# Block 0's expert rows in a mixer kernel: V rows gathered two quarters later, weighted three quarters later, in 33 parts instead of 28

### What does this kernel compute?

```python
def dsa_mix(q, k, v, q_idx, k_idx, w_idx):              # attention of the mixer, 4 blocks of 128 queries
    ...
        I = jnp.einsum('bqh,bqhs->bqs', wb, jax.nn.relu(s)) * idx_scale
        _, sel = lax.top_k(I, topk)                      # 128 of up to 512 keys
    ...
    merged = jax.nn.sigmoid(ga) * (ya @ w_a[l]) + jax.nn.sigmoid(gb) * (yb @ w_b[l])
    x = x + g1[:, None] * (merged @ w_out[l])

def peer_ffn(h, wq, subkeys, u, vtab):
    qry = (hf @ wq).reshape(T, PEER_HEADS, 2, PEER_DKEY // 2)
    sc = jnp.einsum('thpd,hpnd->thpn', qry, subkeys)
    ...                                                  # top 16 of each half, top 16 of their 256 sums
    gates = jax.nn.softmax(top_s, axis=-1)
    ...
        a = jax.nn.gelu(jnp.einsum('td,thkd->thk', xb, u[eb]), approximate=False)
        return jnp.einsum('thk,thkd->td', gb * a, vtab[eb])
```

### What does the change do?

Block 0's work is numbered by steps q. At step q, GpSimd gathers U quarter q and V quarter q-6 (before: V quarter q-4), VectorE takes the dot products of U quarter q, and TensorE adds V quarter q-7 (before: q-4). The steps 4 to 21 stand beside the top-k and attention of blocks 1 to 3 (four beside each top-k, two in each attention, where four were), 22 and 23 in `ya_wa`, 24 and 25 in `yb_wb`, 26 to 29 in the output product, 30 to 38 in the queries. Finding a head's experts (`find0`) and normalising its gates (`weigh0`) become two parts at different steps. The product buffer becomes two, the spread matrix three. The first 11 small loads have four buffers, two of them in XR and FQ. The load of the subkeys for blocks 1 to 3 is moved behind the second query weight. Block 0's last sum (`finish_first`) follows the first two heads' dot products of the bulk.

```diff
+    QUARTERS0 = 4 * PH
+    V_LAG, ADD_LAG = 6, 7
+    TOPK_HOOK = {b: [4 + 6 * (b - 1) + n for n in range(4)] for b in LATER}
+    HEAD_HOOK = {b: {2: 8 + 6 * (b - 1), 5: 9 + 6 * (b - 1)} for b in LATER}
+    YA_HOOK, YB_HOOK = {3: 22, 7: 23}, {3: 24, 7: 25}
+    OUT_HOOK = [26, 27, 28, 29]
+    QUERY_HOOK = list(range(30, QUARTERS0 + ADD_LAG))
...
-    FIRST_ROWS = [("u", 0, k) for k in range(PK)]
-    for head in range(1, PH):
-        for quarter in range(4):
-            FIRST_ROWS += [("u", head, 4 * quarter + k) for k in range(4)]
-            FIRST_ROWS += [("v", head - 1, 4 * quarter + k) for k in range(4)]
-    FIRST_ROWS += [("v", PH - 1, k) for k in range(PK)]
+    FIRST_ROWS = []
+    for q in range(QUARTERS0 + V_LAG):
+        if q < QUARTERS0:
+            FIRST_ROWS += [("u", q // 4, 4 * (q % 4) + k) for k in range(4)]
+        if q >= V_LAG:
+            FIRST_ROWS += [("v", (q - V_LAG) // 4, 4 * ((q - V_LAG) % 4) + k) for k in range(4)]
...
-        w_small = [WR[:, 2048 * s:2048 * s + 2048] for s in range(2)]
+        w_small = [WR[:, 0:2048], WR[:, 2048:4096], XR[:, 0:2048], FQ[:, 0:2048]]
...
+            lane_of.append(len(lane_of) % (4 if len(small) <= 11 else 2))
...
-                if name == "wout_1":
+                if name == "wq_1":
                     sp.wait_ge(filled, fills[("ybT", NB - 1)] + 1)
+                    sp.wait_ge(v0_used, PK * 5)
                     sp.dma_start(skT, peer_subkeys).then_inc(sk_in, 16)
...
-            for head in range(PH):
-                pool.wait_ge(route0_done, head + 1)
-                for quarter in range(4):
-                    gather_u0(head, quarter)
-                    if head:
-                        gather_v0(head - 1, quarter)
-            for quarter in range(4):
-                gather_v0(PH - 1, quarter)
+            for q in range(QUARTERS0 + V_LAG):
+                if q < QUARTERS0:
+                    if q % 4 == 0:
+                        pool.wait_ge(route0_done, q // 4 + 1)
+                    gather_u0(q // 4, q % 4)
+                if q >= V_LAG:
+                    gather_v0((q - V_LAG) // 4, (q - V_LAG) % 4)
...
+            def hook(q):                     # ScalarE
+                unit, part = q // 4, q % 4
+                if part == 0 and 1 <= unit <= PH:
+                    gelu0(unit - 1)
+                if part == 1 and 1 <= unit <= PH:
+                    take_spread(unit - 1)
+                if part == 2 and 1 <= unit < PH - 1:
+                    gates_exp(unit + 2)
+                if part == 3 and 1 <= unit < PH - 1:
+                    take_turn(unit + 1)
...
+            def hook(q):                     # VectorE
+                unit, part = q // 4, q % 4
+                if q < QUARTERS0:
+                    dots_quarter(unit, part)
+                if part == 0 and 1 <= unit <= PH:
+                    weights0(unit - 1)
+                if part == 1 and 1 <= unit < PH - 1:
+                    dve.wait_ge(u0_used, PK * unit + 8)
+                    find0(unit + 1)
+                if part == 2 and 1 <= unit < PH - 1:
+                    weigh0(unit + 1)
...
             for b in LATER:
                 h2_block(b, x2[:, b - 1, :], h2[:, b - 1, :])
+            for q in OUT_HOOK[3:] + QUERY_HOOK[0:3]:
+                hook(q)
```

More of the change, by code:

```diff
@@ L121, in plan_heads @@
             plan(("pT", b, h), "A")
-            if b and h == 0:
-                plan_turn(2 * b + 1)
             if h:
                 plan(("yb", b, h - 1), "V")
+            if b and h in HEAD_HOOK[b]:
+                plan_hook(HEAD_HOOK[b][h])
             if b == 0 and h in FIRST_GATES:
@@ L158, in hybrid_hgrn2_dsa_peer_kernel @@
             plan(("I", b, h), "A")
-        plan_turn(2 * b)
-        for key in BESIDE[b]:
+        for quarter, key in enumerate(BESIDE[b]):
             plan(key, "A")
-        plan(("spread", 2 * b - 1), "A")
+            plan_hook(TOPK_HOOK[b][quarter])
         plan_heads(b)
-        plan(("spread", 2 * b), "A")
     for j in range(KD):
         plan(("ya_wa", j), "V")
-    plan(("spread", PH - 1), "A")
+        if j in YA_HOOK:
+            plan_hook(YA_HOOK[j])
     for b in LATER:
@@ L171, in hybrid_hgrn2_dsa_peer_kernel @@
         plan(("yb_wb", j), "V")
+        if j in YB_HOOK:
+            plan_hook(YB_HOOK[j])
     for n in range(4):
@@ L332, in hybrid_hgrn2_dsa_peer_kernel @@
         w_loaded = [sem(f"w_loaded{s}") for s in range(NW)]
-        small_loaded = [sem(f"small_loaded{s}") for s in range(2)]
+        small_loaded = [sem(f"small_loaded{s}") for s in range(4)]
         ada_in = [sem(f"ada_in{s}") for s in range(2)]
@@ L441, in hybrid_hgrn2_dsa_peer_kernel, with small_used @@
             small_tile(f"wq_{n}", 18 + n, ("qry", 2 * n + 1))
-        def small_used(eng, place_of):
-            eng.wait_ge(filled, fills[list(small.values())[place_of][2]] + 1)
+        def small_used(eng, i):
+            last = [m for m in range(i) if lane_of[m] == lane_of[i]][-1:]
+            if last:
+                eng.wait_ge(filled, fills[list(small.values())[last[0]][2]] + 1)
         def small_weights(eng, name, n=256):
             i = small[name][0]
-            eng.wait_ge(small_loaded[i % 2], 16 * (i // 2 + 1))
-            return w_small[i % 2][:, 0:KD * min(n, 256)].rearrange("p (k n) -> p k n", n=n)
+            lane = lane_of[i]
+            eng.wait_ge(small_loaded[lane], 16 * lane_of[:i + 1].count(lane))
+            return w_small[lane][:, 0:KD * min(n, 256)].rearrange("p (k n) -> p k n", n=n)
         def wait_tile_used(eng, name):
@@ L527, in _ @@
                     sp.dma_start(skT0, peer_subkeys).then_inc(sk0_in, 16)
-                if i >= 2:
-                    small_used(sp, i - 2)
+                lane = lane_of[i]
+                if i == 2:
+                    sp.wait_ge(filled, fills[("mT", 1)] + 1)
+                small_used(sp, i)
                 if name == "ik":
-                    sp.dma_start(w_small[i % 2][:, 0:KD * P], w_ik).then_inc(small_loaded[i % 2], 16)
+                    sp.dma_start(w_small[lane][:, 0:KD * P], w_ik).then_inc(small_loaded[lane], 16)
                 else:
-                    sp.dma_start(w_small[i % 2], w_packed[number]).then_inc(small_loaded[i % 2], 16)
+                    sp.dma_start(w_small[lane], w_packed[number]).then_inc(small_loaded[lane], 16)
                 if name == "wb_0":
@@ L797, in beside @@
             def beside(b):
-                for key in BESIDE[b]:
+                for quarter, key in enumerate(BESIDE[b]):
                     take(key, (m1 if key[0] == "ga" else m2)[:, key[1], :], lambda ps: ps[:, 0:TG])
+                    if b:
+                        hook(TOPK_HOOK[b][quarter])
             def exp_row(b, h):
@@ L814, in gates_exp @@
                 nc.scalar.activation(g_now[:, :], g_now[:, :], ACT.Exp).then_inc(route_x, 1)
-            def exp0(head):
-                if head < PH:
-                    gates_exp(head + 1)
             def take_turn(head):
-                if head < PH:
-                    take(("turn", head), ei_v[:, head * PK:(head + 1) * PK], lambda ps: ps[:, 0:PK])
+                take(("turn", head), ei_v[:, head * PK:(head + 1) * PK], lambda ps: ps[:, 0:PK])
             def gelu0(head):
@@ L827, in gelu0 @@
                     act.wait_ge(products0_set, head)
-                nc.scalar.activation(aw0[:, PK:2 * PK], aw0[:, 0:PK], ACT.Gelu).then_inc(gelu0_ready, 1)
+                nc.scalar.activation(aw0[:, 0:PK], products0[head % 2], ACT.Gelu).then_inc(gelu0_ready, 1)
             def take_spread(head):
-                if head:
-                    act.wait_ge(v0_used, PK * head)
-                take(("spread", head), spread, whole)
+                if head >= 2:
+                    act.wait_ge(v0_used, PK * (head - 1))
+                take(("spread", head), spread[head % 2 if head != 6 else 2], whole)
+            def hook(q):
+                unit, part = q // 4, q % 4
+                if part == 0 and 1 <= unit <= PH:
+                    gelu0(unit - 1)
+                if part == 1 and 1 <= unit <= PH:
+                    take_spread(unit - 1)
+                if part == 2 and 1 <= unit < PH - 1:
+                    gates_exp(unit + 2)
+                if part == 3 and 1 <= unit < PH - 1:
+                    take_turn(unit + 1)
             def heads(b):
@@ L845, in heads @@
                          lambda ps: ps[:, 0:W].rearrange("p (a b) -> p a b", a=W // P))
-                    if b and h == 0:
-                        take_turn(2 * b + 1)
+                    if b and h in HEAD_HOOK[b]:
+                        hook(HEAD_HOOK[b][h])
                     if b == 0 and h in FIRST_GATES:
@@ L920, in _ @@
             open_gates(m2)
-            gelu0(PH - 1)
-            take_spread(PH - 1)
+            for q in YA_HOOK.values():
+                hook(q)
             for b in LATER:
                 take(("ybT", b), ybT[:, :, (b - 1) * P:b * P], quads)
```

(74 more changed lines are left out.)

69 lines of the change are left out of this document (31 added, 38 removed).

### Where does the old version spend its time?

One profiled execution on the slowest core, in us unless ns is written; L12 is line 12 of the kernel. 1 busy time (PEld: TensorE's weight loads), 2 busy tenths in 40 slices (PEclk: granted clock), 3 DMA queues, 4 the chain that ended last, 5 costly groups with the idle time before them and its releaser, 6 DMA issues.

```text
span 2085.5 us, 19340 instructions
## 1 busy us (share of the span) xinstructions
PE 1535.1 (74%) x4720; PEld 767.3 (37%) x4720; DVE 1282.1 (61%) x2964; ACT 395.7 (19%) x890; POOL 1100.5 (53%) x1074
## 2 busy tenths in 40 slices
PE   5999798776566567599988765767765776766776
PEld 2544546532223233276643322323322332322332
DVE  5654422657696885223676677757677766777745
ACT  2124321111102122002232111211111211112210
POOL 0000000526665457510577777777777777777775
PEclk9999899887686787799999888779887887988888
DMA  9751142848878589942799999999999999999997
GB/s 365 273 201 75 66 182 101 313 140 335 311 292 287 220 294 323 348 170 73 273 410 348 405 378 381 391 365 370 385 386 374 393 405 334 376 387 400 386 396 303
DMA packets 172576, 636.97 MB, mean 305 GB/s; under 512 B 21089, under 2 KB 21217, under 8 KB 167905
## 3 DMA queue, kind: packets, MB, share of 16 engines
q0 software_dynamic: 147456, 536.94, 67.9%
q1 hardware_dynamic: 25058, 99.29, 12.8%
HBM read 634.06 MB, written 2.10 MB: 305 GB/s over the span
## 4 chain that ended last, share of the span: by engine, by line
PE 46%; DMA 16%; issue 13%; DVE 12%; POOL 10%; ACT 2%; SPq 0%; POOLq 0%; DVEq 0%; ACTq 0%
PE PS L1280 20%; PE PS L992 18%; DMA WR<-in_peer_u,idx_now 7%; POOL WR L637 6%; DMA WR<-in_peer_v,idx_now 6%; PE PS L1114 3%; POOL WR L606 2%; DVE MODS L1757 2%; DVE XR L1757 2%; PE PS L1244 2%; POOL WR L592 2%; DMA WR<-in_w_packed 1%; PE PS L998 1%; DMA XR<-in_x 1%; DVE VG L1654 1%
## 5 line engine op out<-in xcount | busy, mean ns | idle before, releaser
L1280 PE MATMUL PS<-WR,SM 128*128 128x512 f32 x1520 | 710.5, 631 | 299.6 <-ACT SM L964 299.6
L1280 PEld LDWEIGHTS PS<-WR,SM 128*128 128x128 f32 x1520 | 307.1, 204 | 704.2 <-issue 387.7
L637 POOL DMA_INDIRECT WR<-in_peer_u,idx_now x384 | 406.2, 1058 | 144.6 <-issue 96.4
L637 POOL DMA_INDIRECT WR<-in_peer_v,idx_now x384 | 391.4, 1019 | 122.7 <-issue 110.4
L1757 DVE CUSTOM_DVE_ANT_0 MODS<-WR,HT 128x1024 f32<-128x1024 f32 x192 | 235.4, 1226 | 138.7 <-DMA WR<-in_peer_u,idx_now 132.0
L592 POOL DMA_INDIRECT WR<-in_peer_u,AI x128 | 152.5, 1191 | 290.3 <-DVE onorm L1561 135.4
L1757 DVE CUSTOM_DVE_ANT_0 XR<-WR,HT 128x1024 f32<-128x1024 f32 x192 | 235.3, 1225 | 32.3 <-DMA WR<-in_peer_u,idx_now 27.5
L1114 PE MATMUL PS<-WR,VG 128*32 128x512 f32 x512 | 93.5, 867 | 128.9 <-DMA WR<-in_peer_v,idx_now 128.9
L606 POOL DMA_INDIRECT WR<-in_peer_v,idx_now x128 | 133.5, 1043 | 103.2 <-PE PS L1114 69.1
L992 PE MATMUL PS<-HT,WR 128*128 128x384 f32 (+1 forms) x464 | 177.9, 543 | 8.0 <-DMA WR<-in_w_packed 7.7
L957 ACT ACTIVATE aw<-aw 128x16 f32<-128x16 f32 x24 | 5.2, 216 | 716.2 <-DVE aw L1757 716.2
(11 more groups left out here) (290 smaller groups left out, 1625.7 us busy)
## 6 DMA issues: line engine op xcount, KB each, us to landing
WR<-in_w_packed SPq DMA_DIRECT2D x34, 1024.0 KB, 6.9
WR<-in_w_in SPq DMA_DIRECT2D x4, 4096.0 KB, 13.8
XR<-in_w_ada SPq DMA_DIRECT2D x16, 1024.0 KB, 5.3
WR<-in_w_ada SPq DMA_DIRECT2D x4, 2048.0 KB, 13.1
WR<-in_peer_v,idx_now POOLq DMA_INDIRECT x512, 6.4
WR<-in_peer_u,idx_now POOLq DMA_INDIRECT x384, 6.1
WR<-in_w_out SPq DMA_DIRECT2D x1, 4096.0 KB, 13.1
WR<-in_w_in SPq DMA_DIRECT2D x1, 3072.0 KB, 12.6
```

What stands on the lines that cost most here:

```text
L637: pool.indirect_dma_start(row(slot), None, src[0], bass.IndirectOffsetOnAxis(ap=now[:, k:k + 1], axis=0)).then_inc(arrived[slot], 16)
L1280: last = nc.tensor.matmul(sums[:, h, :], diag[:, k, :], row(k)[:, 512 * h:512 * h + 512], start=False, stop=ends and k == ks - 1)
```

### How fast was the old version?

| | |
|---|---|
| time, median of 3 | 2091.34 us (2090.91 to 2093.1) |
| the profiled execution, its own time | 2087.29 us |
| its span | 2085.5 us |
| mean granted TensorE clock | 0.853 |
| busy share of PE / DVE / ACT / POOL | 74% / 61% / 19% / 53% |
| block 0's V gathers issued | 413.6 to 926.8 us |
| one dot product with a U row (L1576), mean | 1.22 us |
| first score of block 1 to 3's experts copied for VectorE | 978.81 us |
| start of one query matmul group to the next, 972.77 and 978.60 | 5.83 us |
| first dot product of the bulk (L1757) | 1017.35 us |

### Did it help?

The edit saved 4.1% of the run time.

The changed kernel takes 2005.43 us (median of 4, 2000.17 to 2009.95) against 2091.87 us for the kernel before beside it. The ratio is 0.9586, 95% interval 0.9554 to 0.9617: 86 us less. The profiled execution took 2009.95 us and is the slowest of the four; they lie in two pairs, near 2001 and near 2010 us, so a difference of less than about 5 us between two medians is not resolved.

The account below looks back on a forecast made before the run. A loop of TensorE and VectorE was taken to bound the kernel from about 440 to 880 us. Gains of 45, 35 and 12 us, less 30, gave 2030 us, 8 times in 10 between 1995 and 2072 us.

Parts of the forecast that it names:

- Asking for V rows a step ahead: Attention stage: nearly all of TensorE's 129 us waiting for V rows goes; 45 of VectorE's 61 us of waits gained.
- Relief of VectorE in the attention stage: Six U quarters and one head's search leave the attention stage for branches, output product and queries: 35 us gained.
- The small-load buffers: Kernel start: four buffers for the first small loads take most of two 8 us waits off the chain: 12 us gained.
- The later start of the bulk: End of block 0: nine steps among the queries add 18 us to TensorE and delay the bulk's gathers: 30 us lost.
- The prediction's rival: Attention stage gives back only 20 us, ring of 10 starts bulk 45 us late: about 2110 us; slower overall 0.11.

### Why was the prediction right, and where it was not?

The forecast was 2030 us with a range of 1995 to 2072 us, clearly faster; measured were 2005 us. Direction and range held. The gain is about 25 us larger than forecast, and one step of the sum was wrong in its mechanism.

**The main cause of the 86 us** is no single part but three together, 72.8 us of it. Put back one at a time, they cost about the same: the four buffers for the first small loads 22.6 us (2028.05), the new places of block 0's steps 21.4 us (2026.87), the lead, that is gathering V rows one step before they are added, 17.5 us (2022.97). With all three undone the kernel took 2078.27 us, 72.8 us more than the changed one; 12 us of the gain remained (8 to 18 by the interval), which belong to what stayed: adding three quarters later, weighting one step later, the search for head 2 behind the start of the top-k, and the smaller moves. Of these only the search in two parts was undone alone, and it gave nothing (2002.19 us without it).

**Asking for V rows a step ahead, said to give back most of 45 us of VectorE's waits in the attention stage: the step that failed.** The forecast was that TensorE would stop waiting for V rows and that VectorE, which waited 61 us for products behind them, would gain 45. The wait of TensorE for V rows did go, from 128.9 to 26.7 us, and came back to 106.9 us with the lead alone undone. But the attention stage lasted 299.2 us without the lead and 298.1 us with it; with the steps at their old places 335.5 and 335.7 us. The mistake was to count VectorE's wait for TensorE as time that would be free once TensorE stopped waiting. With the steps at their old places VectorE waited 42.0 us for attention products without the lead; with it 7.2 us for those and 30.7 us for U rows. With the new places it was 36.1 us for attention products without the lead, and 22.3 us for those and 11.9 us for U rows with it. One wait took the place of the other. The order of the gathers says how: with the lead, two of the four V rows of a step go into buffers of V rows that TensorE adds only at that same step, and the next U rows stand behind them in GpSimd's queue; without it those buffers are free one step earlier. GpSimd's waits before its V gathers agree: between 410 and 710 us it waited 80.1 us for TensorE to empty buffers with the lead, 4.9 us without. A larger ring was not tried, so that the ring is what keeps the stage at its length is argued, not shown. The lead paid in another place, which the prediction gave it nothing for: in the branches and the output product (137.4 us against 154.6 without it), where TensorE, busy 128 of 137 us, is the limit: it waited 18.4 us for V rows there without the lead and 0.4 us with it, and the stage differs by 17.2 us.

**Relief of VectorE in the attention stage (six quarters of dot products and a search moved out of it), forecast at 35 us: right in mechanism and size.** With the steps at their old places the stage was 37.6 us longer and VectorE busy 34.7 us more. Missed was that branches and output product gain 15.5 us as well; TensorE waited 16.2 us for V rows there with the old places and 0.4 us with the new ones.

**The small-load buffers, forecast at 12 us: right in mechanism, too small.** Undone alone they cost 22.6 us, undone behind the other two 38.3 us, with a scatter of up to 16 us among the executions of one kernel. The forecast read two transfers of 8 us on the chain as two waits of 8 us. TensorE's waits at the ends of these two were 6.2 and 1.4 us, but there were five such waits, 21.0 us in all between 340 and 445 us, and 0.6 us in the changed kernel; the same loads also hold up the products in front of the first top-k, which began 29.4 us later with two buffers.

**The later start of the bulk, forecast at 30 us: nearly right.** From the first query score to the bulk's first dot product it was 82.0 us instead of 45.5, so 36.5 us; 33.4 of them come from the new places. The chain of waits of the changed kernel shows TensorE's period for one query with its step at full clock: the query product (L1022), its scores (L1300) and the V add (L1143).

```profile
883.42 5.36 PE PS L1022 x16
888.78 0.67 PE PS L1300 x6
889.45 1.85 PE PS L1143 x16
```

That is 7.9 us instead of 5.83, near the 2 us for each of nine steps that were forecast. At these lengths nine scores with V adds and eight queries take 65.6 us. TensorE took 77.0 us from the first score to the end of the last V add (922.8 us): it waited 7.6 us for V rows, 6.8 of them at once, and ran the products behind that wait more slowly. Another 5 us passed to the bulk's first dot product. VectorE waited in that stretch too, 822 to 930 us: for the bulk's first U rows, for the last U rows of block 0, and for an exponential that stands in ScalarE's queue behind copies of query results.

```profile
DVE MODS L1804 <- DMA WR<-in_peer_u,idx_now: 19.9, 1, 19.9
DVE XR L1625 <- DMA WR<-in_peer_u,AI: 16.9, 2, 16.7
DVE st L1789 <- ACT g_now L840: 13.4, 1, 13.4
```

But these waits did not set the start: GpSimd's wait in front of the first bulk gathers (L661), same stretch, is for block 0's last V adds, as the prediction had said:

```profile
POOL WR L661 <- PE PS L1143: 13.4, 1, 13.4
```

The prediction's rival, a slower kernel in which the ring of ten buffers makes each late step wait for its own gathers and the bulk begins 45 us late, named the mechanism that was at work: in the same stretch GpSimd waited 25.3 us for V adds before its V gathers, and VectorE 16.7 us at once for U rows. Its other half, only 20 us back in the attention stage, did not come: 51.8 came back there. (Its 20 us back and 45 us late give 2116 us, or 2104 with the 12 us of the buffers; it said about 2110.)

**Overlooked: the wait of 28.7 us for Gelu and the search behind it.** In the kernel before, this was VectorE's longest single wait in front of the top-k, and the search for head 2 followed it, 12.0 us, before VectorE took up the index scores. With the three parts undone but weighting and search later, VectorE waited 28.6 us for the index scores instead, and the stretch from the first dot product to the top-k went from 64.9 to 52.5 us: by 12.4 us, about the length of the search. Only with four buffers as well did the wait for the index scores fall, to 11.3 us.

That the sum came out within 25 us of the time is in part luck, as its errors stood against each other. Of the 45 us that it gave to the lead in the attention stage the runs show 1. Against that stand about 17 us for the lead behind that stage, 15 for the places there and 3 more in the stage, 11 to 26 more for the buffers, 12 for what stayed with the three parts undone, and 6 more of loss.

### What carries over to other kernels?

When two engines wait for each other through a ring of buffers, an earlier request need not shorten the loop if the ring stays the same size: here 62 us less of waiting for V rows left the attention stage as long as it was. Look for the wait that will take the place of the one removed, and give a removed wait its full value only where its engine is the busy one. Work moved out of a stage is worth about its busy time on the engine that limits that stage (34.7 us of busy time, 37.6 us of stage here); what it costs where it lands is to be counted along that stage's own chain. The start of a stage, where an engine has nothing to do until the first weights and copies are through, can be worth nearly as much as the long stage behind it: 43.7 us were gained up to the top-k, 51.8 in the attention stage.

### What did the runs show of the hardware?

TensorE's granted clock was lower where TensorE had stood idle. Between first dot product and top-k it was 0.85 with TensorE busy 49.70 of 64.90 us in the kernel before, and 1.00 (the 2.4 GHz level throughout) with 36.17 of 36.80 us in the changed one:

```profile
389.10:454.00 64.90, 49.70 (x141) 27.69 (x142) 34.31 (x87) 10.22 (x23) 20.15 (x17) 0.85 0.64 244
```

```profile
373.50:410.30 36.80, 36.17 (x119) 20.59 (x119) 23.22 (x43) 6.17 (x16) 21.98 (x17) 1.00 1.00 391
```

In the kernel before, TensorE waited 6.2 us for weights up to 393.06 us. The clock had fallen to 0.50 (the 1.2 GHz level) in that wait, stayed there for the first products behind it, and was 1.00 again from 399 us:

```profile
390.00:393.00 3.00, 0.00 (x0) 0.00 (x0) 3.00 (x7) 0.00 (x0) 2.12 (x2) 0.50 0.99 411
393.00:396.00 3.00, 2.94 (x5) 1.73 (x6) 3.00 (x7) 0.00 (x0) 2.70 (x2) 0.50 1.03 416
396.00:399.00 3.00, 3.00 (x10) 1.65 (x10) 3.00 (x7) 0.00 (x0) 2.69 (x2) 0.93 1.03 408
399.00:402.00 3.00, 3.00 (x11) 1.81 (x10) 3.00 (x7) 0.49 (x1) 2.39 (x3) 1.00 0.97 377
```

So this wait for weights cost more than itself: the products behind it ran slower too. How much of the 28.1 us that the stretch up to the top-k gained is clock was not separated.

A gather is longer than its bar. One gather of 512 KB most often fills 0.94 us on GpSimd, and the data of V rows land 6.4 us after the issue in the kernel before and 6.5 us in the changed one (medians of 512 gathers). The Trainium skill, "Perfetto Trace Analysis", section "DMA Instruction — SWDGE (GPSIMD)", says that such a bar ends with the writing of the descriptors and not with the data, which the trace bears out.
